# A hybrid RWKV-7/NSA decoder step: order of the first transposes, of VectorE's centring and of the modulation's products

**Profiler page.** One profiled execution on the slowest core, in us unless ns is written; L12 is line 12 of the kernel. 1 busy time (PEld: TensorE's weight loads), 2 busy tenths in 40 slices (PEclk: granted clock), 3 DMA queues, 4 the chain that ended last, 5 costly groups with the idle time before them and its releaser, 6 DMA issues.

```text
span 1929.7 us, 52708 instructions
## 1 busy us (share of the span) xinstructions
PE 1797.7 (93%) x23279; PEld 1445.7 (75%) x23279; DVE 671.5 (35%) x1804; ACT 510.6 (26%) x1215; POOL 100.1 (5%) x155
## 2 busy tenths in 40 slices
PE   4999999998988898999999899999999989999997
PEld 3776777777776677899988764587777778999984
DVE  5240125666664333111012310304888232111104
ACT  2112223333331122111112210313887231111103
POOL 2111100000000002000001000000000001000002
PEclk9999999999999998999999899898999999999998
DMA  8565745333333488999987993354000287999944
GB/s 304 172 236 187 262 132 166 102 101 108 114 115 121 159 228 312 356 411 416 417 334 222 202 232 120 122 134 121 2 2 2 57 360 261 411 413 417 416 162 162
DMA packets 195382, 413.48 MB, mean 214 GB/s; under 512 B 53686, under 2 KB 135314, under 8 KB 186674
## 3 DMA queue, kind: packets, MB, share of 16 engines
q1 hardware_dynamic: 176386, 357.95, 54.0%
q0 software_dynamic: 11040, 39.85, 5.7%
q10 hardware_dynamic: 7760, 12.79, 1.9%
HBM read 356.84 MB, written 57.91 MB: 215 GB/s over the span
## 4 chain that ended last, share of the span: by engine, by line
PE 45%; issue 7%; DVE 5%; DMA 2%; ACT 1%; DVEq 1%; POOL 0%; ACTq 0%; SPq 0%
PE bank L2002 12%; PE bank L1997 6%; PE bank L2015 5%; PE bank L2021 4%; PE bank L1724 3%; PE bank L2881 3%; PE bank L2991 1%; PE bank L1990 1%; PE bank L3026 1%; PE bank L1979 1%; DMA region_b<-in_cmp_w_dram 1%; PE bank L2938 1%; PE bank L2102 1%; DVE region_a L3292 1%; PE bank L2813 1%
## 5 line engine op out<-in xcount | busy, mean ns | idle before, releaser
L1997 PE MATMUL bank<-wu,slot_x 128*32 128x384 f32 x1056 | 122.5, 497 | 4.5 <-issue 4.5
L1997 PE MATMUL bank<-wg,slot_x 128*32 128x384 f32 x1056 | 119.7, 493 | 3.8 <-ACT slot_x L2191 2.4
L2002 PE MATMUL bank<-wu,slot_x 128*32 128x128 f32 x1056 | 122.6, 277 | 0.0
L2002 PE MATMUL bank<-wg,slot_x 128*32 128x128 f32 x1056 | 121.1, 275 | 0.0
L2002 PEld LDWEIGHTS bank<-wu,slot_x 128*32 128x32 f32 x1056 | 117.4, 113 | 3.0
L2015 PE MATMUL bank<-wd,actT 128*32 128x384 f32 x1056 | 117.5, 486 | 1.3 <-ACT actT L2214 1.3
L2021 PE MATMUL bank<-wd,actT 128*32 128x256 f32 (+1 forms) x704 | 118.1, 326 | 0.0
L2002 PEld LDWEIGHTS bank<-wg,slot_x 128*32 128x32 f32 x1056 | 114.6, 111 | 0.4
L640 PE MATMUL bank<-xm,wp 128*128 128x272 f32 x480 | 113.3, 395 | 0.0
L640 PEld LDWEIGHTS bank<-xm,wp 128*128 128x128 f32 x480 | 90.4, 190 | 20.5 <-issue 2.7
L2427 DVE TENSOR_TENSOR act<-bank,act 128x384 f32<-128x384 f32 x32 | 17.9, 558 | 249.8 <-PE bank L2002 249.8
(11 more groups left out here) (646 smaller groups left out, 4012.5 us busy)
## 6 DMA issues: line engine op xcount, KB each, us to landing
wg<-in_moe_w_gate_dram SPq DMA_DIRECT2D x22, 2048.0 KB, 11.4
wu<-in_moe_w_up_dram SPq DMA_DIRECT2D x22, 2048.0 KB, 16.1
wd<-in_moe_w_down_dram SPq DMA_DIRECT2D x22, 2048.0 KB, 11.5
xT<-in_ada_w_dram SPq DMA_DIRECT2D x40, 1024.0 KB, 6.0
w<-in_moe_w_gate_dram SPq DMA_DIRECT2D x10, 2048.0 KB, 11.6
fT<-in_moe_w_up_dram SPq DMA_DIRECT2D x10, 2048.0 KB, 16.2
gall<-in_moe_w_down_dram SPq DMA_DIRECT2D x10, 2048.0 KB, 11.2
wp<-in_rwkv_w_rkv_dram SPq DMA_DIRECT2D x24, 512.0 KB, 4.6
```

The lines of the kernel that those rows point to most:

```text
L1997: mm = pe.matmul(ps[32 * j:32 * j + 32, 0:GW], x[:, k, 32 * j:32 * j + 32], w[:, k, 0:GW], start=k == 0, stop=k == KT - 1)
L2002: mm = pe.matmul(ps[96:128, q * 128:(q + 1) * 128], x[:, kk, 32 * q:32 * q + 32], w[:, kk, GW:FF], start=kk == 0, stop=kk == KT - 1)
```

**Starting point.**

- median of three runs: 1934.34 us (1934.26 to 1943.77)
- the profiled execution's own time: 1931.51 us
- its span, first to last instruction: 1929.7 us
- mean granted TensorE clock: 0.977 of full speed
- busy: PE, DVE, ACT, POOL: 1797.7, 671.5, 510.6, 100.1 us
- HBM traffic: 215 GB/s over the span

**Computes.**

```python
def rms_norm(x, g):
    xf = x.astype(jnp.float32)
    y = xf * lax.rsqrt(jnp.mean(xf * xf, axis=-1, keepdims=True) + NORM_EPS)
    return (y * g.astype(jnp.float32)).astype(x.dtype)

def modulate(h, shift, scale):
    return h * (1 + scale[:, None, :]) + shift[:, None, :]
```

```python
sa = jnp.einsum('bhij,bhj->bhi', s, a_t)
s = s * w_t[:, :, None, :] + sa[..., None] * b_t[:, :, None, :] + v_t[..., None] * k_t[:, :, None, :]
...
mu = jnp.mean(y, axis=-1, keepdims=True)
var = jnp.mean(jnp.square(y - mu), axis=-1, keepdims=True)
yn = ((y - mu) * lax.rsqrt(var + LNX_EPS)).reshape(B, T, C) * P['rwkv_lnx_w'][l] + P['rwkv_lnx_b'][l]
```

**Modification.** At the beginning PE turns the tokens first and the vectors behind them; ACT waits for the tokens alone, squares them, and applies Silu behind the squares; PE's waits for Silu and for all copies move behind the sums of squares. In the recurrence DVE's centring goes to the head of step 0, and the late quarter products go in pairs, 0 and 1 in step 4, 2 and 3 in step 6, ahead of the other products of these steps. All operations stay as they are, with their sizes.

```diff
         def _(pe):
             pe.wait_ge(S("pool_made"), 1)
+            pe.wait_ge(S("x_loaded"), 32)
+            for g in range(9):
+                if g >= 8:
+                    pe.wait_ge(S("in_ev"), g - 7)
+                if g < 8:
+                    t, h = g // 2, g % 2
+                    for q in range(4):
+                        k = 4 * h + q
+                        mm = pe.transpose(bank[g][:, q * 128:(q + 1) * 128], B.xt[:, t, k * 128:(k + 1) * 128], ident[:])
+                else:
...
+                mm.then_inc(S("in_tr"), 1)
             pe.wait_ge(S("vec_loaded"), 16 * 17)
+            pe.wait_ge(S("in_ev"), 3)
             for g in range(4):
                 rows = (72, 64, 128, 24)[g]
-                mm = pe.transpose(bank[0][:, g * 128:g * 128 + rows], B.vs[0:rows, g, :], ident[0:rows, 0:rows])
+                mm = pe.transpose(bank[2][:, g * 128:g * 128 + rows], B.vs[0:rows, g, :], ident[0:rows, 0:rows])
             mm.then_inc(S("in_tr"), 1)
-            pe.transpose(bank[1][:, 0:112], B.vs[0:112, 4, :], ident[0:112, 0:112]).then_inc(S("in_tr"), 1)
-            pe.wait_ge(S("x_loaded"), 32)
-            for g in range(2, 11):
...
+            pe.wait_ge(S("in_ev"), 4)
+            pe.transpose(bank[3][:, 0:112], B.vs[0:112, 4, :], ident[0:112, 0:112]).then_inc(S("in_tr"), 1)
+
+            pe_norm_sum(pe, B, 0)
             pe.wait_ge(S("cact_ready"), 1)
             pe.wait_ge(S("in_ev"), 11)
-
-            pe_norm_sum(pe, B, 0)
             for j in range(ADA_FIRST):
...
-            act.wait_ge(S("in_ev"), 1)
-            act.activation(B.cact[:, :, 0:NC].rearrange("p k n -> p n k"), B.vT[:, 0, 0:72].rearrange("p (n k) -> p n k", k=KT), ACT.Silu)\
-               .then_inc(S("cact_ready"), 1)
             act_norm(act, B, 0)
...
         def _(dve):
+            dve.memset(B.cact[:], 0.0)
...
+            dve.drain()
 
             dve.wait_ge(S("pool_made"), 2)
...
     if n in (0, 2, 4):
-        act.wait_ge(S("x_ready"), n) if n else act.wait_ge(S("in_ev"), 11)
+        act.wait_ge(S("x_ready"), n) if n else act.wait_ge(S("in_ev"), 9)
...
+    if n == 0:
+        act.wait_ge(S("in_ev"), 10)
+        act.activation(B.cact[:, :, 0:NC].rearrange("p k n -> p n k"), B.vT[:, 0, 0:72].rearrange("p (n k) -> p n k", k=KT), ACT.Silu)\
+           .then_inc(S("cact_ready"), 1)
     act.wait_ge(S("norm_mm"), n + 1)
...
             if s == 5:
-                pe_late_vector(pe, B, it, 1)
                 pe_first(pe, B, a, c, d, s)
...
-            if s == 6:
-                pe_late_vector(pe, B, it, 3)
+            if s in (4, 6):
+                for i in (s - 4, s - 3):
+                    pe_late_vector(pe, B, it, i)
             if s != 5:
                 pe_first(pe, B, a, c, d, s)
...
-            if 4 <= s <= 5:
-                pe_late_vector(pe, B, it, 2 * s - 8)
...
-            if 0 <= d < PAIRS and s == 5:
+            if 0 <= d < PAIRS and s in (0, 5):
                 dve_tail(dve, B, d, s)
...
-            if 0 <= d < PAIRS and s != 5:
+            if 0 <= d < PAIRS and s not in (0, 5):
                 dve_tail(dve, B, d, s)
```

More of the change, by code:

```diff
@@ L379, in _ @@
             pe.wait_ge(S("pool_made"), 1)
+            pe.wait_ge(S("x_loaded"), 32)
[8 more added lines that the diff above has]
+                else:
+                    for k in range(KT):
+                        mm = pe.transpose(bank[0][:, k * NS:(k + 1) * NS], B.xt[0:NS, 4, k * 128:(k + 1) * 128],
+                                          ident[0:NS, 0:NS])
+                mm.then_inc(S("in_tr"), 1)
             pe.wait_ge(S("vec_loaded"), 16 * 17)
+            pe.wait_ge(S("in_ev"), 3)
             for g in range(4):
                 rows = (72, 64, 128, 24)[g]
-                mm = pe.transpose(bank[0][:, g * 128:g * 128 + rows], B.vs[0:rows, g, :], ident[0:rows, 0:rows])
+                mm = pe.transpose(bank[2][:, g * 128:g * 128 + rows], B.vs[0:rows, g, :], ident[0:rows, 0:rows])
             mm.then_inc(S("in_tr"), 1)
-            pe.transpose(bank[1][:, 0:112], B.vs[0:112, 4, :], ident[0:112, 0:112]).then_inc(S("in_tr"), 1)
-            pe.wait_ge(S("x_loaded"), 32)
-            for g in range(2, 11):
[L388 to L399, removed]
+            pe.wait_ge(S("in_ev"), 4)
+            pe.transpose(bank[3][:, 0:112], B.vs[0:112, 4, :], ident[0:112, 0:112]).then_inc(S("in_tr"), 1)
+            pe_norm_sum(pe, B, 0)
             pe.wait_ge(S("cact_ready"), 1)
             pe.wait_ge(S("in_ev"), 11)
-            pe_norm_sum(pe, B, 0)
             for j in range(ADA_FIRST):
@@ L530, in _ @@
         def _(dve):
+            dve.memset(B.cact[:], 0.0)
             for g in range(11):
                 dve.wait_ge(S("in_tr"), g + 1)
-                if g == 0:
-                    dve.memset(B.cact[:], 0.0)
+                if g < 8:
+                    t, h = g // 2, g % 2
+                    ins = dve.tensor_copy(B.xT[:, 4 * h:4 * h + 4, t * 128:(t + 1) * 128],
+                                          bank[g][:].rearrange("p (k n) -> p k n", k=4))
+                elif g == 8:
+                    ins = dve.tensor_copy(B.xT[:, :, SEQ:T], bank[0][:, 0:KT * NS].rearrange("p (k n) -> p k n", k=KT))
+                elif g == 9:
                     dve.drain()
@@ L537, in _ @@
                         rows = (72, 64, 128, 24)[q]
[L538 to L544, removed]
+                        ins = dve.tensor_copy(B.vT[:, q, 0:rows], bank[2][:, q * 128:q * 128 + rows])
                 else:
-                    ins = dve.tensor_copy(B.xT[:, :, SEQ:T], bank[g % 8][:, 0:KT * NS].rearrange("p (k n) -> p k n", k=KT))
+                    ins = dve.tensor_copy(B.vT[:, 4, 0:112], bank[3][:, 0:112])
                 ins.then_inc(S("in_ev"), 1)
+            dve.drain()
             dve.wait_ge(S("pool_made"), 2)
```

**Estimate beforehand.** PE, busy for 93% of the span, bounds the kernel, so only its waits can be won. Beginning -5.6, centring -3.6 and quarters two by two -1.1 make -10.3 us: 1924.0 us, range 1915 to 1932.

**After the run.** New time over old: 0.994, so faster.

The changed kernel takes 1925.88 us (median of six runs, 1918.80 to 1930.10) against 1936.48 us for the kernel before on the same chip (six runs, 1927.84 to 1943.77): a ratio of **0.994 [0.9911, 0.9969]**, 0.6% faster. The prediction was 1924.0, faster by 10.3 us; measured are 10.6. A second measurement of the changed kernel, among the experiments, gave 0.9933 [0.9906, 0.996].

A forecast was written before the change was run, and what follows sets the result against it.

The forecast's parts named there:

- The sum: Whole kernel: beginning -5.6, centring -3.6, quarters in pairs -1.1, together -10.3 us, to 1924.0; chance 0.46.
- The beginning: Before the recurrence: tokens ahead of vectors start ACT's squares at 18.6, 5.6 us earlier (5.4 to 6.1), carried to the end.
- rival (c): Beginning, ACT: a table switch costs twice 1.28 us, root ready 1.8 us after the sums: 1925.8; chance 0.07.
- Centring: Recurrence, step 0: centring in DVE's idle time shortens PE's wait at line 1029; 3.6 us gained in five turns (2 to 5).
- Two by two, full turns: Turns 1 to 6, quarters in pairs: late data traded for bank waits, +0.3 us a turn, +1.8 in six (-3 to +4).
- The new waits: PE, steps 4 to 6: bank waits before lines 1105, 1041 and 1116 of 0.6, 1.0 and 0.8 us, formerly filled by quarters.
- Turns 7 and 8: Quarters start in idle time, next data asked for earlier: turn 7 -5.3 us (-2 to -6.5), turn 8 -0.8.
- Turn 0: First turn: line 1036 stands behind quarter 1's late data, +5.3 us; about 2.1 come back; +3.2 (1 to 5).
- rival (d): Steps 4 to 6: three new waits lower the granted clock, a fall per turn 0 to 7: 1946 us; chance 0.04.

**Why the prediction was right.**

**The sum** was -10.3 us; measured were -10.6 and, in the second measurement, 0.67% or -13. The three parts alone were forecast at -5.6, -3.6 and -1.1. By the ratios they are -7.0 [-11.8, -2.1], -4.3 [-8.7, +0.2] and +1.2 [-4.1, +6.4] (each ratio less 1, times 1934.67): each agrees, within an interval of 5 us to either side. The prediction's margin of 0.5% is as wide as its forecast, and the interval of the ratio reaches to 0.3%: "faster" was right, but not by much.

**The beginning.** Forecast 5.6, seen 6.3, of which 0.95 is PE's start at 10.45 and not at 11.4. Tokens from standstill cost more than I gave them: first transpose to first square took 18.00 - 10.45 = 7.55 us, forecast 18.6 - 11.4 = 7.2. The lead reached turn 0 whole (267.99 against 274.27 for one product near its head), but was not carried on whole, as forecast: in the beginning alone turn 0 is 2.7 us longer than before. There the clock falls behind line 1077's wait, and with this wait filled turn 0 took 41.1 us, as in the kernel before (41.2). The prediction has no term for it.

**The tables, rival (c).** It fell. The loads are 1.28 us each, and Silu starts 0.01 us behind its load's end (22.50 + 1.28 = 23.78). The Trainium skill (ScalarE: Activation LUTs, What ACT_TABLE_LOAD costs) has 1.28 for the load, which agrees, and 1.38 more for a drain; here no such time lies around either of the two loads behind the squares. By that figure, an estimate, the root would have come at 22.5 + 2.66 + 0.32 + 2.66 = 28.1 and not at 26.35.

**Centring.** Forecast: DVE up to 0.8 sooner and line 1029's waits near 0.5 each; measured 0.78, and 3.4 / 6 = 0.57 (alone) or 3.8 / 6 = 0.63. Worth 2.9 us in turns 1 to 6 alone (forecast 3.6).

**Two by two, full turns.** The new waits were forecast at 0.6, 1.0 and 0.8; they are 4.8 / 7 = 0.69, 6.8 / 7 = 0.97 and 4.1 / 5 = 0.82. Turn 3 was to lose 0.5 between the head of step 4 and line 1047, and lost 0.1. For turns 1 to 6 I took +1.8 (-3 to +4): two by two alone shows +0.5 against the kernel before, the changed kernels -3.2 and -4.6 against the one without two by two, whose own granted clock was 0.98 from 312 to 590 us.

**Turns 7 and 8.** Forecast -5.3 - 0.8 = -6.1; two by two alone shows -6.2, the changed kernels -5.1 and -6.0 against the kernel before.

**Turn 0: the term that was mis-sized.** It was put at "**+3.2** (1 to 5)": the data land late, so line 1036 waits, and 2.1 come back behind it. The waits are as the forecast implies (line 1036 later by 5.3, less two quarters of 1.0; measured 0.88 + 2.44 = 3.3), but turn 0 is 4.9 to 8.3 us longer than in the kernels with the quarters apart (49.6 and 51.6 against 44.6 and 43.2). The step left out is what the clock does in and behind a wait of 2.4 us: from 294 to 312 us it was 0.62 to 0.91, and with the waits filled 1.00, which made turn 0 1.1 and 3.1 us shorter. The 48.4 that are left are still 3.8 to 5.2 more than with the quarters apart: so much the order itself costs, near the upper end of the forecast's 1 to 5, and the clock comes on top. That is rival (d)'s mechanism, in one place and behind a long wait, not in all turns behind the new bank waits. I had named the row for it, the fall behind the wait of 3.2 us in turn 7, and counted it only where it went away. The Trainium skill (TensorE: Matmul & The Clock Gate, A second HAM failure mode) says that short pauses between groups can make the clock swing. Behind the bank waits of turns 1 to 6 that did not happen; window of 320 to 592 us of the changed kernel (length, PE busy, granted clock, DMA share, GB/s):

```profile
320.00:592.00 272.00, 243.41 (x6113) 1.00 0.34 107
```

17 bank waits of 0.7 to 1.0 us lie in it, and the clock stands at 1.00, as it does in the changed kernel's second profile. So the swing that the section describes was not seen behind these waits. Single short waits are not free of it, though. The kernel before, at the end of turn 2 (PE's timeline, and a window):

```profile
397.37 0.71 PE L1087 MATMUL bank<-ident,stio 64*128 64x64 f32 x8 [0.74 <-DVE Lp L1391]
...
401.95 0.30 PE L1127 MATMUL bank<-ident,STh 128*64 128x128 f32 x1 [0.89 <-DVE rkv L1435]
```

```profile
402.00:405.60 3.60, 3.60 (x33) 0.53 0.05 9
```

Behind waits of 0.74 and 0.89 us the clock falls. The same two waits stand at the end of most turns without a fall; several other profiles, two by two alone among them (at 507.2 us), show one such fall. What decides it stays open.

**The sum came out partly by luck.** In the profiles the stretches don't add up to it: at the end of turn 8 the changed kernel is 5.6 us ahead of the kernel before, and 6.8 in its second profile, where the terms give 10.3. Turn 0 lost 8.3 and 10.3 us instead of 3.2. Turns 1 to 6 came out 2.5 and 3.9 us shorter than before, where centring and two by two together were to give -3.6 + 1.8 = -1.8, and the start was 0.7 and 1.6 better than forecast; that makes up for 1.4 and 3.7 of the 5.1 and 7.1 lost in turn 0. The medians still differ by 10.6 and 12.6, for the kernel before was profiled in an execution faster than its median (1931.51 against 1936.48) and the changed kernel in slower ones (1930.10 and 1931.14 against 1925.88 and 1923.39). Where in the kernel the rest of the gain arises, single profiles don't show.

**What to carry to other kernels.**

When work is moved out of a place, look up what it used to hide there and price that wait; here 15.7 us of bank waits took the place of 8.3 us of late data and the trade was about even (turns 1 to 6 of two by two alone: 0.5 us longer). Of a wait that appears on PE, count the clock behind it too: a row at half clock next to the wait (1.94 for a quarter that takes 1.07) tells it. Whether a wait will have such a fall, these runs don't let one forecast. Where one iteration is different from the others (turn 0's buffers not yet ahead), give it its own order.

**What was unexpected.**

- Eight and fourteen idle products on PE, 2.0 and 3.6 us of work, kept the granted clock at 1.00 behind two waits in turn 0 where it had been 0.76 and 0.62 to 0.91. Turn 0 got shorter by 2.8 us with the eight, by 1.1 and 3.1 with the fourteen; of the whole kernel's time no gain could be shown.
- The changed kernel's six runs lie within 11.3 us, and much of that is the clock: 1918.80 us at 0.977 and 1930.10 at 0.971 give 1874.7 and 1874.1 when time is multiplied by clock. This product differs by 6.6 us in the six runs and puts all three parts below the kernel before, where the ratios do so for the beginning alone.
- The rest of the kernel behind turn 8, some 1268 us, differs by up to 10 us between profiles.
